# The scan's steps between whole tiles of the next group's projection: reordering TensorE's instructions in a decoder trunk kernel

## The chip, the cores and the metric

One NeuronCore of a Trainium2 chip runs the whole kernel in one launch. The metric is the device time of that launch in microseconds (us). TensorE is called PE below, VectorE DVE, ScalarE ACT, GpSimd POOL, and SyncE SP.

## The reference, cut to what matters

The kernel computes one inference step of a two-layer decoder trunk. Layer 0 mixes tokens with a Mamba-2 scan (SSD) over 512 prompt rows and 8 samples of 4 rows each (544 rows in all). Eight groups of four heads are scanned one after the other:

```python
u = h @ w_in_a[l]                                   # z, x, B, C, dt, memory queries
xbc, conv_new = causal_conv(u[..., D_INNER:D_INNER + CONV_DIM], conv_prev, conv_w, conv_b)
...
decay_ls = jnp.exp(jnp.where(causal, seg, -jnp.inf))
cb = jnp.einsum('bclgn,bcsgn->bcgls', Cc, Bc)
y_diag = jnp.einsum('bcgrls,bcsgrp->bclgrp', cb[:, :, :, None] * decay_ls, xd)
states = jnp.einsum('bclgn,bclgrp->bcgrpn', Bc, xd * decay_end[..., None])
final, prev = lax.scan(step, init, (chunk_decay, states))
y_off = jnp.einsum('bclgn,bcgrpn->bclgrp', Cc, prev) * jnp.exp(acum)[..., None]
y = y_diag + y_off                                  # then + d_skip * x, gated by silu(z)
```

Everything else (four SwiGLU halves, the attentions, the norms, the shared keys and values) is as in the kernel before and is untouched.

## The kernel before, in words

All weights are streamed from HBM in pieces of 512 KB. ACT copies each piece into a rounded high part `whi` (L557) and DVE subtracts to get a low part `wlo` (L1528); PE then forms three products for each block.

**The projection of a group** (`Dense` "ssd") has six tiles of 128 columns, j = 0 to 5: B, C, two tiles of x, two tiles of the gate z. Each tile is computed in two halves of 272 rows: `half(g, j, h)` is 24 matmuls at L1236 into PSUM bank h (0 or 1). There are only these two banks for it, so `half(g, j, h)` first waits (semaphores `pf0`, `pf1`) until ACT has read the same half of the tile before. For tiles 0 to 3 ACT reads it in `conv_in(g, ti)`: L793 copies bank 0 into `pre`, L795 and L796 copy bank 1, then L557 splits a weight piece and L800, L801 begin the convolution that DVE carries on (`conv`, L1760, L1762). For tiles 4 and 5 ACT reads it in `gate` (L818), the first of which waits for `group_end`, which DVE signals when it has finished the group before.

**The scan of a group** is `period(g)`, one on each engine. The first and the last period are written out; the six between are three passes of a hardware loop of two periods. Each engine takes its instructions strictly in the order in which they are written. PE's period begins with `half` of its own tiles 4 and 5 and a set of transposes and small products, the last of which is L1340. Between the remaining steps stand the halves of tiles 0 to 3 of the following group, called `ahead(j, h)`. In the last period `ahead` does nothing. The steps are:

- `spread(h)` (L1274), h = 0 to 3: one matmul that spreads head h's running decay over all partitions of PSUM bank 2. ACT's `decay(h)` reads it (L844 a copy, L847 an exponential); DVE's `seg(h)` (L1871, L1873) subtracts into `Lh`; POOL multiplies `Eh` (L2200); ACT's `pair_decay(h)` (L851, L852) takes the exponential of `Lh`; DVE's `masked(h)` (L1878, L1879) multiplies by the causal product. `spread(h)` for h > 0 waits until `decay(h - 1)` has read the bank.
- the small spread for the sample rows (L1347, signal `bcs_ready`), and the chunk states (L1355).
- `state_rows(q)` (L1283), transposes of the old states, read by ACT (L856).
- `heads(p)` (L1297, L1299, L1301), the output of two heads; it needs `masked` and POOL's product for both.
- the samples' old-state product (L1373, signal `yoff_ready`), `new_states(q)` (L1311) into banks 4 and 5, which DVE adds to the state (L1898 a product, L1902 the addition); `new_states(1)` waits until DVE has read what `new_states(0)` left.
- final transposes (L1380, L1383), read by ACT (L876) and DVE.

ACT's part of a period, after `decay(0)`, runs in this order:

```python
decay(1); pair_decay(1); ahead(1)
decay(2); pair_decay(2)
decay(3); state_rows(1); pair_decay(3)
ahead(2)
```

where ACT's `ahead(ti)` is `conv_in` of the following group. DVE's part is `seg(2)`, a weight split, `seg(3)`, `masked(2)`, `masked(3)`, `conv(ahead, 1)`, a weight split, the sample product (L1924), `new_states(0)`, `conv(ahead, 2)`, `new_states(1)`, the group's output (L1932 to L1943), `group_end`, and then in the next period a weight split, `conv(g, 3)` and the rest. (In the code these calls stand on lines of their own.)

Of the kernel before, what the change touches and what calls it, by code (L numbers as in the profile page):

```python
# [110 lines left out]
def gx(g, mul, add):  # L111


    return g * mul + add if isinstance(g, int) else g[0] * (2 * mul) + (g[1] * mul + add)


def following(g):
    return g + 1 if isinstance(g, int) else (g[0], g[1] + 1)
# [6 lines left out]
def periods(eng, body):  # L125


    body(0)
    with eng.Fori(0, NG // 2 - 1) as i:
        body((i, 1))  # L130
        body((i, 2))
    body(NG - 1, last=True)
# [26 lines left out]
def build_trunk(nc, A, O):  # L159
    with ExitStack() as ctx:  # L160
# [818 lines left out]
        def _(pe):  # L979
# [234 lines left out]
            for l in range(DEPTH):  # L1214
                ffn(l, 0)
                if l == 0:
# [10 lines left out]
                    def half(g, j, h):  # L1227


                        if h == 0:  # L1230
                            pe.wait_ge(s["w_lo"], gx(g, 6, d.u0 + j + 3))
                        pe.wait_ge((s["pf0"], s["pf1"])[h], gx(g, 6, j + 1))
                        slot = (d.u0 + j) % 2
                        for k in range(KD):
                            for w, x in ((whi, hH), (whi, hL), (wlo, hH)):
                                mm = pe.matmul(PS[:, h, 0:HT], w[:, slot, k * P:(k + 1) * P], x[:, k, h * HT:(h + 1) * HT],  # L1236
                                               start=k == 0 and w is whi and x is hH, stop=k == KD - 1 and w is wlo)
                        mm.then_inc((s["ph0"], s["w_mm"])[h], 1)
# [21 lines left out]
                    def period(g, last=False):  # L1260
# [4 lines left out]
                        def ahead(j, h):  # L1265
                            if not last:
                                half(following(g), j, h)

                        def spread(h):
                            if h == 0:  # L1270
                                pe.wait_ge(s["btok_ready"], gx(g, 1, 1))
                            else:
                                pe.wait_ge(s["bc_read"], gx(g, 4, h))
                            pe.matmul(PS[:, 2, :], selg[:, h:h + 1].to_broadcast([2 * NH, P]), acHL[:, 0:SEQ], start=True, stop=True).then_inc(s["bc_ready"], 1)  # L1274

                        def state_rows(q):
                            if q == 0:
                                pe.wait_ge(s["s0_in"], gx(g, 32, 32))
                                pe.wait_ge(s["xd_ready"], gx(g, 1, 1))
                            else:  # L1280
                                pe.wait_ge(s["s0t_evac"], gx(g, 2, 1))
                            for b in range(NB):
                                tr = pe.transpose(PS[:, 4 + b // 4, (b % 4) * P:(b % 4 + 1) * P], S0[:, q, b, :], ident)  # L1283
                            tr.then_inc(s["s0t_ready"], 1)

                        def heads(p):


                            pe.wait_ge(s["m_ready"], gx(g, 4, 2 * p + 2))
                            pe.wait_ge(s["c_ready"], gx(g, 4, 2 * p + 2))  # L1290
                            if p == 0:
                                pe.wait_ge(s["st_done"], gx(g, 1, 1))
                                pe.wait_ge(s["bcs_read"], gx(g, 1, 1))
                            pair = [(h * PD, slice((2 * p + h) * PD, (2 * p + h + 1) * PD), h) for h in range(2)]
                            for c in range(NCH):
                                for r, w, h in pair:
                                    pe.matmul(PS[r:r + PD, 6 + p, c * P:(c + 1) * P], xd[:, c, w], Lh[:, h, c * P:(c + 1) * P], start=True, stop=c == 0)  # L1297
                                for r, w, h in pair if c else ():
                                    pe.matmul(PS[r:r + PD, 6 + p, c * P:(c + 1) * P], ST[:, c - 1, w], Eh[:, h, c * P:(c + 1) * P], start=False, stop=True)  # L1299
                            for r, w, h in pair:  # L1300
                                pe.matmul(PS[r:r + PD, 3, 128 + p * NS:128 + (p + 1) * NS], xd[0:NS, NCH, w], Lh[0:NS, h, SEQ:T], start=True, stop=True).then_inc(s["y_used"], 1)  # L1301

                        def new_states(q):
                            if q == 0:
                                pe.wait_ge(s["s0t_evac"], gx(g, 2, 2))
                                pe.wait_ge(s["bz_ready"], gx(g, 1, 1))
                            else:
                                pe.wait_ge(s["news_read"], gx(g, 2, 2))
                            for k in range(2):
                                r = slice((2 * q + k) * NS, (2 * q + k + 1) * NS)  # L1310
                                mm = pe.matmul(PS[:, 4 + k, :], xdd[r, NCH, q * P:(q + 1) * P], BZ[r, :, :].rearrange("p b n -> p (b n)"), start=True, stop=True)  # L1311
                            mm.then_inc(s["news_ready"], 1)
# [26 lines left out]
                        for q in range(4):  # L1339
                            tr = pe.transpose(PS[0:27, 7, q * P:(q + 1) * P], cvn[:, q, 0:27], ident)  # L1340
                        tr.then_inc(s["cvt_ready"], 1)
                        ahead(0, 0)

                        spread(0)
                        pe.wait_ge(s["small_read"], gx(g, 1, 1))
                        for h in range(4):
                            mm = pe.matmul(PS[:, 3, h * NS:(h + 1) * NS], selg[:, h:h + 1].to_broadcast([2 * NH, P]), acHL[:, SEQ:T], start=True, stop=True)  # L1347
                        mm.then_inc(s["bcs_ready"], 1)
                        ahead(0, 1)

                        pe.wait_ge(s["xdd_ready"], gx(g, 1, 1))
                        pe.wait_ge(s["cbm_ready"], gx(g, 1, 1))
# [8 lines left out]
                        heads(0)  # L1361
                        spread(2)
                        ahead(2, 0)
                        spread(3)
                        state_rows(1)
                        ahead(2, 1)

                        pe.wait_ge(s["bc_read"], gx(g, 4, 4))
                        pe.wait_ge(s["s0t_evac"], gx(g, 2, 2))
# [3 lines left out]
                            mm = pe.matmul(PS[r:r + NS, 2, 0:256], CZ[:, b, :], S0T[:, b, :], start=b < 4, stop=b >= 4)  # L1373
                        mm.then_inc(s["yoff_ready"], 1)
                        new_states(0)
                        ahead(3, 0)
                        heads(1)
                        pe.wait_ge(s["yos_ready"], gx(g, 1, 1))
                        for q in range(2):
                            tr = pe.transpose(PS[:, 2, q * P:(q + 1) * P], ST[:, NCH - 1, q * P:(q + 1) * P], ident)  # L1380
# [2 lines left out]
                            tr = pe.transpose(PS[:, 3, 192 + q * P:192 + (q + 1) * P], yos[:, q * P:(q + 1) * P], ident)  # L1383
                        tr.then_inc(s["y_ready"], 1)
                        new_states(1)
                        ahead(3, 1)
                    periods(pe, period)
                    for h in range(2):
                        pe.wait_ge((s["pf0"], s["pf1"])[h], NG * 6 + 1)
# [924 lines left out]
```

## Time and profile before

| what | us |
|---|---|
| time before, median of 3 runs | 3270.42 |
| lowest and highest of them | 3264.65, 3271.12 |
| the profiled execution's own time | 3272.59 |
| its span, first to last instruction | 3270.9 |
| the seven periods that carry the following group's tiles, in it | 398.14 |

The profile is of one execution. Its rows give the start and length of instructions in us from the start of the span; a value in brackets at the end of a row of the timeline is the time for which the engine sat idle before that row, with what released it. The column PEclk is the share of its full clock that TensorE was granted: 1.00 is 2.4 GHz and 0.50 is 1.2 GHz.

### The profile page before, as it was taken

The page shows a single profiled execution, that of the slowest core. Times are in us where ns is not written, and L with a number is a line of the kernel's source. Part 1 is how long each engine was busy: PE and PEld are TensorE (multiplying, and loading weights), DVE is VectorE, ACT ScalarE, POOL GpSimd, SP SyncE. Part 2 cuts the span into 40 slices and gives each one's busy share as a digit, 9 for nine tenths or more (in the row PEclk, how much of TensorE's full clock was granted, in tenths as well). Part 3 has the DMA queues.
Part 4 walks back from the last instruction along what each step waited for, and adds up shares of the span by engine and source line. Part 5 has one row for each costly group of instructions (what it writes and reads, how often), then busy time and mean ns, then how long its engine had stood idle before and what let it go on. Part 6 is the DMA issues. An engine that isn't in the chain of part 4 may idle for free.

```text
span 3270.9 us, 55111 instructions
## 1 busy us (share of the span) xinstructions
PE 3029.4 (93%) x22232; PEld 2822.0 (86%) x22232; DVE 1471.1 (45%) x2111; ACT 1148.2 (35%) x1631; POOL 253.8 (8%) x388
## 2 busy tenths in 40 slices
PE   6999998999997979999999899999898689899996
PEld 5799997988896849899999689999896468899996
DVE  4544424787877134354432534432432332544423
ACT  3433322555554333243322323332213232333322
POOL 0000000122222110000000000000001120000000
PEclk9999999999998999999999899999999798999998
DMA  6433232242332342222322242322323411232321
GB/s 206 131 88 90 83 89 66 78 111 80 101 100 75 116 169 78 77 71 83 90 86 88 69 131 85 90 87 83 120 83 138 151 46 53 61 90 83 88 88 51
DMA packets 444958, 306.48 MB, mean 94 GB/s; under 512 B 12516, under 2 KB 415644, under 8 KB 444700
## 3 DMA queue, kind: packets, MB, share of 16 engines
q1 hardware_dynamic: 421780, 231.03, 24.5%
q0 software_dynamic: 19744, 69.48, 6.3%
q10 hardware_dynamic: 3328, 4.47, 0.4%
q8 instruction: 78, 1.28, 0.2%
q14 instruction: 28, 0.23, 0.0%
HBM read 282.73 MB, written 22.20 MB: 93 GB/s over the span
## 4 chain that ended last, share of the span: by engine, by line
PE 81%; DVE 10%; issue 3%; ACT 3%; DMA 2%; ACTq 0%; POOL 0%; SPq 0%; DVEq 0%; POOLq 0%
PE PS L986 60%; PE PS L1055 5%; PE PS L1236 4%; PE PS L1032 2%; DVE yT L1547 1%; DVE rb L1532 1%; PE PS L1128 1%; PE PS L1150 1%; PE PS L1418 1%; PE PS L1488 1%; DMA kvn<-kvs 1%; PE PS L1169 1%; DVE Lh L1871 1%; DVE wlo L1528 1%; DVE Lh L1873 1%
## 5 line engine op out<-in xcount | busy, mean ns | idle before, releaser
L1528 DVE TENSOR_TENSOR wlo<-raw,whi 128x1024 fp32r<-128x1024 f32 (+2 forms) x401 | 488.6, 1218 | 763.2 <-ACT whi L557 753.0
L986 PE MATMUL PS<-hH,whi 128*128 128x272 f32 x3280 | 682.1, 289 | 15.1 <-DVE hL L1543 7.6
L986 PE MATMUL PS<-hH,wlo 128*128 128x272 f32 x3280 | 681.0, 289 | 0.0
L986 PE MATMUL PS<-hL,whi 128*128 128x272 f32 x3280 | 678.1, 288 | 0.0
L557 ACT ACTIVATE whi<-raw 128x1024 fp32r<-128x1024 f32 (+2 forms) x401 | 412.8, 1029 | 624.8 <-PE PS L986 551.7
L986 PEld LDWEIGHTS PS<-hH,whi 128*128 128x128 f32 x3280 | 518.5, 189 | 17.8 <-issue 16.3
L986 PEld LDWEIGHTS PS<-hL,whi 128*128 128x128 f32 x3280 | 517.5, 189 | 0.0
L986 PEld LDWEIGHTS PS<-hH,wlo 128*128 128x128 f32 x3280 | 514.0, 190 | 0.0
L986 PE MATMUL PS<-H,whi 128*128 128x272 f32 x1984 | 411.4, 289 | 5.7 <-DVE L L1976 2.5
L986 PE MATMUL PS<-H,wlo 128*128 128x272 f32 x1984 | 412.0, 289 | 0.0
L986 PE MATMUL PS<-L,whi 128*128 128x272 f32 x1984 | 410.3, 288 | 0.0
L986 PEld LDWEIGHTS PS<-H,whi 128*128 128x128 f32 x1984 | 313.1, 189 | 6.3 <-issue 5.0
L986 PEld LDWEIGHTS PS<-L,whi 128*128 128x128 f32 x1984 | 312.9, 189 | 0.0
L986 PEld LDWEIGHTS PS<-H,wlo 128*128 128x128 f32 x1984 | 311.1, 190 | 0.0
L1236 PE MATMUL PS<-hH,whi 128*128 128x272 f32 x768 | 230.4, 300 | 7.2 <-issue 5.5
L1236 PE MATMUL PS<-hH,wlo 128*128 128x272 f32 x768 | 224.8, 293 | 0.0
L1236 PE MATMUL PS<-hL,whi 128*128 128x272 f32 x768 | 224.1, 292 | 0.0
L752 ACT ACTIVATE H<-prod 128x544 f32 x88 | 57.9, 658 | 398.3 <-DVE prod L1694 398.3
L1236 PEld LDWEIGHTS PS<-hH,whi 128*128 128x128 f32 x768 | 147.8, 192 | 21.7 <-issue 18.3
L748 ACT ACTIVATE sg<-sg 128x544 f32<-128x544 f32 x88 | 58.1, 660 | 268.1 <-DVE sg L1685 268.1
L1236 PEld LDWEIGHTS PS<-hL,whi 128*128 128x128 f32 x768 | 147.9, 193 | 0.0
L1236 PEld LDWEIGHTS PS<-hH,wlo 128*128 128x128 f32 x768 | 147.6, 192 | 0.0
(369 smaller groups left out, 3429.4 us busy)
## 6 DMA issues: line engine op xcount, KB each, us to landing
raw<-in_w_ffn_gu SPq DMA_DIRECT2D x176, 512.0 KB, 3.9
kvr<-in_cache_mem_kv POOLq DMA_DIRECT2D x32, 1024.0 KB, 8.7
raw<-in_w_in_a SPq DMA_DIRECT2D x57, 512.0 KB, 4.0
raw<-in_w_ffn_down SPq DMA_DIRECT2D x64, 448.0 KB, 3.8
rawm<-in_w_mem_kv SPq DMA_DIRECT2D x32, 512.0 KB, 4.7
raw<-in_w_ffn_down SPq DMA_DIRECT2D x32, 512.0 KB, 4.1
raw<-in_w_out_a SPq DMA_DIRECT2D x24, 512.0 KB, 3.9
raw<-in_w_in_b SPq DMA_DIRECT2D x20, 512.0 KB, 3.9
```

What stands on the lines that cost most here:

```text
L557: act.activation(whi[:, slot, 0:nk * P], src, ACT.Copy).then_inc(s["w_hi"], 1)
L748: act.activation(sg[:, b, :], sg[:, b, :], ACT.Silu).then_inc(s["silu_done"], 1)
L752: act.activation(H24[:, bass.ds(2 * i + b, 1), :], prod[:, b:b + 1, :], ACT.Copy).then_inc(s["mid_hi"], 1)
L986: mm = pe.matmul(PS[:, bank + h, 0:HT], w[:, slot, k * P:(k + 1) * P], x[:, h * HT:(h + 1) * HT], start=first and w is whi and x is hi_k, ...
L1032: mm = pe.matmul(PS[:, 4 + h, 0:HT], ones, sq[:, h * HT:(h + 1) * HT], start=start, stop=stop)
L1055: mm = pe.matmul(PS[:, bank, :], x[:, 2 * q + kk, t0:t0 + P], w[:, (d.u0 + q) % 2, kk * 512:(kk + 1) * 512], start=q == 0 and kk == 0 and ...
L1128: mm = pe.matmul(PS[:, 4 + 2 * (h % 2) + r // 2, (r % 2) * NM:(r % 2 + 1) * NM], q[:, 2 * h + k, r * P:(r + 1) * P], KT[(2 * h + k) // 4][ ...
L1150: mm = pe.matmul(PS[:, 2 + k, :], kvr[:, 1, t, (2 * h + k) * P:(2 * h + k + 1) * P], PT[:, t, :], start=t == 0, stop=t == 1)
L1169: tr = pe.transpose(PS[:, pairs[st % 3] + j // 2, (j % 2) * 256 + t * P:(j % 2) * 256 + (t + 1) * P], kvr[:, idx % 4, st % 2, c:c + P], ident)
L1236: mm = pe.matmul(PS[:, h, 0:HT], w[:, slot, k * P:(k + 1) * P], x[:, k, h * HT:(h + 1) * HT], start=k == 0 and w is whi and x is hH, stop= ...
L1418: mm = pe.matmul(PS[:, g, 0:n_], M1[:, 12 + g * QH + h, i * P:(i + 1) * P], KTd[:, 2 * g + h // 2, first * P:(i + 1) * P], start=True, sto ...
L1528: dve.tensor_tensor(wlo[:, slot, 0:nk * P], src, whi[:, slot, 0:nk * P].bitcast(F32), ALU.subtract).then_inc(s["w_lo"], 1)
```

## The change

Only PE's order of instructions in `period` is changed. No instruction is added, removed or resized, and no wait or signal is altered; each moves with its step.

```diff
                         tr.then_inc(s["cvt_ready"], 1)
+                        spread(0)
                         ahead(0, 0)
-
-                        spread(0)
+                        ahead(0, 1)
                         pe.wait_ge(s["small_read"], gx(g, 1, 1))
                         for h in range(4):
                             mm = pe.matmul(PS[:, 3, h * NS:(h + 1) * NS], selg[:, h:h + 1].to_broadcast([2 * NH, P]), acHL[:, SEQ:T], start=True, stop=True)
                         mm.then_inc(s["bcs_ready"], 1)
-                        ahead(0, 1)
...
                         heads(0)
                         spread(2)
                         ahead(2, 0)
+                        ahead(2, 1)
                         spread(3)
                         state_rows(1)
-                        ahead(2, 1)
+                        ahead(3, 0)
...
                         mm.then_inc(s["yoff_ready"], 1)
                         new_states(0)
-                        ahead(3, 0)
                         heads(1)
+                        ahead(3, 1)
                         pe.wait_ge(s["yos_ready"], gx(g, 1, 1))
...
                         new_states(1)
-                        ahead(3, 1)
```

The order of PE from `spread(2)` on is therefore, before: `ahead(2,0)`, `spread(3)`, `state_rows(1)`, `ahead(2,1)`, sample product, `new_states(0)`, `ahead(3,0)`, `heads(1)`, final transposes, `new_states(1)`, `ahead(3,1)`. After: `ahead(2,0)`, `ahead(2,1)`, `spread(3)`, `state_rows(1)`, `ahead(3,0)`, sample product, `new_states(0)`, `heads(1)`, `ahead(3,1)`, final transposes, `new_states(1)`.

## Rows read from the trace of the kernel before

**Rows 1.** The page: shares of the chain that ended last.

```profile
PE 81%; DVE 10%; issue 3%; ACT 3%; DMA 2%; ACTq 0%; POOL 0%; SPq 0%; DVEq 0%; POOLq 0%
```

**Rows 2.** Busy time in stretches, L1340 to L1340: two of the seven periods.

```profile
core 0: us, PE busy (x) PEld busy (x) DVE busy (x) ACT busy (x) POOL busy (x), PEclk, DMA share, GB/s
...
682.31:737.80 55.49, 54.59 (x448) 49.30 (x446) 44.89 (x98) 28.53 (x57) 15.52 (x26) 1.00 0.37 99
737.80:798.33 60.53, 57.18 (x448) 51.93 (x446) 47.59 (x106) 30.50 (x60) 15.26 (x26) 0.94 0.34 92
```

**Rows 3.** All waits of PE, 600 to 1000 us: total, times, longest.

```profile
PE PS L1236 <- issue: 5.5, 2, 2.8
PE PS L1311 <- DVE S L1902: 3.4, 6, 0.6
PE PS L1236 <- ACT sz L818: 1.0, 4, 0.3
```

**Rows 4.** Timeline of PE in the second of the seven periods.

```profile
685.86 0.49 PE L1274 MATMUL PS<-acHL,selg 64*128 64x512 f32 x1
...
701.39 0.39 PE L1236 MATMUL PS<-hH,whi 128*128 128x272 f32 x1
...
704.61 0.49 PE L1274 MATMUL PS<-acHL,selg 64*128 64x512 f32 x1
...
705.88 0.37 PE L1236 MATMUL PS<-hH,whi 128*128 128x272 f32 x1
...
709.05 1.07 PE L1373 MATMUL PS<-S0T,CZ 128*32 128x256 f32 x16
...
711.11 0.39 PE L1236 MATMUL PS<-hH,whi 128*128 128x272 f32 x1
...
714.32 0.66 PE L1297 MATMUL PS<-Lh,xd 128*64 128x128 f32 x8
...
717.53 1.13 PE L1311 MATMUL PS<-BZ,xdd 32*128 32x512 f32 x4 [0.64 <-DVE S L1902]
...
718.59 0.39 PE L1236 MATMUL PS<-hH,whi 128*128 128x272 f32 x1
...
731.25 0.39 PE L1236 MATMUL PS<-hH,whi 128*128 128x272 f32 x1 [0.26 <-ACT sz L818]
```

**Rows 5.** Timeline of ACT in the same period, and one row of the next.

```profile
686.39 0.60 ACT L844 ACTIVATE bcS<-PS 128x512 f32<-128x512 f32 x1 [1.24 <-PE PS L1274]
...
705.61 0.57 ACT L844 ACTIVATE bcS<-PS 128x512 f32<-128x512 f32 x1
...
708.88 0.23 ACT L851 ACTIVATE Lh<-Lh 32x32 f32<-32x32 f32 x1 [1.31 <-DVE Lh L1873]
...
709.53 0.37 ACT L793 ACTIVATE pre<-PS 128x272 f32<-128x272 f32 x1
...
738.10 0.58 ACT L832 ACTIVATE btok<-PS 128x512 f32<-128x512 f32 x1
```

**Rows 6.** Timeline of DVE in the same period.

```profile
691.68 0.43 DVE L1883 COPY ST<-PS 128x256 f32<-128x256 f32 x1 [2.02 <-PE PS L1355]
...
706.69 1.37 DVE L1871 TENSOR_SCALAR Lh<-bcsS,tokg 32x32 f32<-32x32 f32 x1 [0.64 <-ACT Eh L847]
...
714.58 0.42 DVE L1924 TENSOR_TENSOR tmpS<-PS,EASg 128x256 f32<-128x256 f32 x1
...
720.11 1.22 DVE L1898 TENSOR_TENSOR S<-S,cds 128x1024 f32<-128x1024 f32 x1
721.37 1.22 DVE L1902 TENSOR_TENSOR S<-S,PS 128x1024 f32<-128x1024 f32 x1
```

**Rows 7.** Busy time and clock in stretches after two gaps of PE.

```profile
780.05:783.40 3.35, 3.35 (x15) 3.35 (x16) 2.68 (x4) 2.68 (x4) 1.53 (x3) 0.50 0.69 201
...
786.10:795.05 8.95, 8.95 (x73) 8.95 (x73) 2.92 (x12) 2.54 (x5) 0.91 (x4) 1.00 0.80 211
...
1042.00:1045.50 3.50, 3.33 (x32) 3.00 (x32) 0.11 (x1) 0.00 (x0) 1.00 (x2) 0.50 0.05 12
```

**Rows 8.** Timeline of PE in the last period, which has no tiles ahead.

```profile
1042.17 1.12 PE L1297 MATMUL PS<-Lh,xd 128*64 128x128 f32 x8 [5.79 <-DVE Lh L1879]
```

## The prediction

> **What bounds the kernel now.** I began with the page's chain of work that ended last: four fifths of it is PE [rows 1]. Then I cut the scan stage into its periods, from one L1340 to the next. A period takes 55.5 us, and PE is busy for 54.6 of them, DVE for 44.9 and ACT for 28.5 [rows 2]. Five of the seven periods that carry the following group's tiles are like this (55.2 to 55.5 us); two, at the edges of the hardware loop, take 60.5. So PE bounds this stage, and DVE has 10 us to spare in a period, but only as a sum: its work depends on PE's steps in a fixed order. The table of PE's waits from 600 to 1000 us shows how little there is to win. PE waits only 10 us in 400: two gaps of 2.8 us that nothing visible releases, 0.6 us before `new_states(1)` in most periods, and 0.3 us before a half of tile 5 [rows 3]. The last tool is the timeline of one period on each of three engines, from which the step-by-step sums below are made [rows 4 to 6].
>
> **The early part of the period.** `spread(0)` moves ahead of `ahead(0,0)`, and `ahead(0,1)` ahead of the small spread. A half alone takes 3.22 us to the next step (701.39 to 704.61), and a half that follows a half takes 3.06 ((731.25 - 0.26 - 718.59 - 3.22) / 3) [rows 4]. Each of the two joins (tile 0, tile 2) may save up to the difference, 0.16 us: 0 to 2.2 us over seven periods; I take 1. Against that, `spread(0)` waits for ACT's copy L832. In the third period that copy ends at 738.68 [rows 5], and L1340, which starts at 737.80 [rows 2], is over 0.36 us later: 0.5 us of wait. Two other periods have 0.2 and 0.4 us, four have none, so 1.1 us together. DVE gets the small spread later by 3 us, but it waited 2.02 us for the chunk states anyway [rows 6], and those come at the same time as before; `decay(0)` is earlier. The early part sums to nothing.
>
> **`spread(3)` behind a whole tile.** This is the edit that costs. Take the second period. `spread(3)` started at 704.61; now it starts at 701.39 + 3.22 + 3.06 = 707.67 [rows 4]. ACT's L844 began 0.53 us after the start of its spread where it was waiting for it (685.86 to 686.39), so `decay(3)` starts at 708.20. It started at 705.61, since ACT had `pair_decay(2)` before it: the shift is 2.59 us [rows 4, 5]. All that follows on ACT and DVE hangs on it: DVE's `seg(3)` was already waiting for L847 (0.64 us idle), and ACT's `pair_decay(3)` was waiting for `seg(3)` (1.31 us idle) [rows 5, 6]. ACT is in order, and L793 of its `ahead(2)` stands behind `pair_decay(3)`. It moves from 709.53 to 712.12. This L793 is what frees bank 0 for `ahead(3,0)`.
>
> **`ahead(3,0)` brought forward.** PE now reaches `ahead(3,0)` right after `state_rows(1)`. From `spread(3)` to the half behind `state_rows(1)` took 1.27 us (704.61 to 705.88) [rows 4], so PE is there at 708.94. Bank 0 is free at 712.12 + 0.37 + 0.06 = 712.55. The 0.06 us is from the end of a reading (L818) to a half that waited for it, at 731.25. PE sits idle for 3.6 us in every period, with the sample product, `new_states(0)` and `heads(1)` queued behind the waiting half though their inputs are ready. Before, the half had 1.2 us of slack (709.90 to 711.11).
>
> **From there to the end of the period.** The half starts at 712.55 instead of 711.11. Then: half 3.22, sample product and `new_states(0)` 2.06 (709.05 to 711.11), `heads(1)` and final transposes 2.57 (714.32 to 717.53, less 0.64 idle), half 3.22, `new_states(1)` 1.06 (717.53 to 718.59) [rows 4]. The sum is 12.13, so `new_states(1)` ends at 724.68. PE's program of a period ended before at 718.59 + 3.22 = 721.81: 2.87 us later. What is late next is DVE. Its own line is 2.59 us late (L1924 at 717.2, L1898 of the second half done at 723.9), and its second L1902, which started at 721.37, now needs PE's end: about 724.75, or 3.38 us later [rows 6]. Everything up to the release of the last half of tile 5 (output, `group_end`, weight split, `conv(g,3)`, ACT's silu, gate) follows DVE without a gap that could absorb it: that half was already waiting 0.26 us at 731.25 [rows 4]. PE has one half less there now (`ahead(3,1)` stands before `new_states(1)`), so it can't set the time, and the period grows by 3.38 us. The 0.64 us wait at `new_states(1)` is gone, but inside this sum. In the two periods at the loop's edges PE was late by the gap of 2.8 us itself [rows 3], DVE's delay is covered, and the growth is PE's own 2.87.
>
> Sum without the clock: 5 x 3.38 + 2 x 2.87 = 22.6 us, plus 1.1, less 1: **22.7 us**. The bounds are 18 (joins save all, the ACT and DVE shift half a microsecond smaller) and 27 (half a microsecond more in each).
>
> **The clock.** A gap of 3.6 us is new to this part of the stage, and gaps cost more than themselves. After the gap of 2.8 us at 777.23 PE ran from 780.05 at a granted clock of 0.50, and at 1.00 again from 786.10 on [rows 7]: four halves took 15.0 us instead of 12.2, 2.8 us more. The other such gap was followed by the same. After 5.79 us of idleness at 1042.17 PE worked 3.3 us at 0.50, which costs about half of that, 1.7 us [rows 7, 8]. I found six gaps over 2.5 us in this stage, and all six were followed by 0.50; the gaps of 0.3 and 0.6 us were followed by none. So a period's new gap costs between 0 and 3.1 us more. As it is as long as those that did it, I take the middle of 1.7 and 3.1, 2.4 us, in six periods of seven: **14 us**, with 0 and 7 x 3.1 = 22 as ends. All of it lies on the path, because from 712.55 to `new_states(1)` PE is what the others wait for, with DVE's slack of 0.8 us (723.9 to 724.7) already used up. The last period has no tiles ahead and keeps its time.
>
> The Trainium skill's page "TensorE: Matmul & The Clock Gate", section on the HAM clock gate, states the rule behind this: the array's clock is halved after idleness and returns only after sustained work. The trace agrees, with 0.50 in every one of the six cases. By that rule this change is bad twice, once for the gap and once for what follows it; without it the sum would stay at 22.7.
>
> **The sum.** 22.7 + 14 = 36.7 us on the profiled execution's 3272.59. The median of the runs is 2.2 us below that one, so 3270.4 + 36.7 = **3307 us**.
>
> **Rivals.**
> 1. The gap comes but the clock holds in most periods, because no gap between 0.7 and 2.7 us stands in rows that carry tiles. Then 3270.4 + 22.7 = 3293 us.
> 2. The gap feeds on itself: the low clock stretches the halves of tile 3 in all seven periods at 3.1 us, and DVE's later release of the last gate leaves a second gap at the half of tile 5 with 1 to 2 us more in a period. 22.7 + 22 + 10 = 55: 3325 us. Against it: the stretch before that half is 9 us of unbroken halves.
> 3. The other sign: faster. If `ahead(3,0)` found bank 0 free, only the joins (up to 2.2 us) and the wait of 0.64 us at `new_states(1)`, in five periods, would be left, 5 us less: 3265 us. That is decided at one point: L793 must be done 3.6 us sooner than in my sum. One of two things would do it: ACT's `ahead(2)` not being held by `pair_decay(3)`, or `decay(3)` not needing the moved spread. The order in the code and the idle 1.31 and 0.64 us [rows 5, 6] speak against both.
> 4. No change to be seen: the 10 us in which DVE is not busy and the two gaps of 2.8 us take the delay up. The wait of 0.26 us at the end of the period says that they don't.
>
> **Chances.** My forecast, gap and low clock, 0.67; rival 1, 0.15; rival 2, 0.11; rival 3, 0.04; rival 4, 0.03. The likeliest case alone runs from 3299 to 3314. The range takes rival 1 in with its lower bound (3270 + 18 = 3288) and stops at 3318. Slower by over 0.2%, 0.93; within 0.2%, 0.03; faster by over 0.2%, 0.04. A difference of 0.2% (6.5 us) is about what a measurement of this kernel can tell from none, as the runs before lie within it.
>
> **What would show it.** In the profile after: (1) L793 of `ahead(2)` about 2.6 us later against L1340; (2) a new wait of PE at L1236, released by ACT's `pre` at L793, seven times, 3.6 us each, some 25 us in total; (3) the waits of L1311 on L1902 gone; (4) `spread(0)` waiting on `btok` for half a microsecond or less in three periods; (5) periods of 59 us without and 61 to 62 us with a low clock, and PEclk of 0.94 to 0.97 in most; (6) the stages before 627 and after 1025 us the same but shifted. It would be wrong if the wait at L1236 is shorter than 2.5 us or if the clock stays at 1.00 behind it.

## The result, and the profile after

The changed kernel takes 3311.78 us (median of 5 runs, 3295.27 to 3314.52) against 3269.16 us before (5 runs). The ratio is 1.0122 with a 95% interval of 1.0096 to 1.0147, so it is 1.2% slower. The profiled execution is the quickest of its runs: 3295.27 us, span 3293.5 us. That span is only 22.6 us over the one of before, though the seven periods alone are 36.6 us longer in it; what stands behind them was 12.1 us shorter in this execution (see after_again). A second set of five runs, taken later beside other kernels, gave 3305.07 us against 3265.29, ratio 1.0126 (1.0106 to 1.0146).

First the seven periods, from L1340 to L1340, in the kernel after (columns as in [rows 2]):

```profile
625.16:686.59 61.43, 57.51 (x448) 51.65 (x447) 44.93 (x99) 29.69 (x58) 15.55 (x26) 0.94 0.33 90
686.59:748.02 61.43, 57.57 (x448) 51.69 (x445) 44.75 (x100) 29.59 (x58) 15.50 (x26) 0.94 0.33 90
748.02:811.91 63.89, 57.38 (x447) 51.64 (x445) 46.48 (x106) 29.80 (x58) 15.28 (x26) 0.95 0.33 87
811.91:872.25 60.34, 56.48 (x448) 50.59 (x447) 43.51 (x96) 28.74 (x57) 15.51 (x26) 0.97 0.34 91
872.25:938.11 65.86, 59.29 (x447) 53.39 (x445) 47.22 (x106) 30.65 (x60) 16.52 (x26) 0.92 0.31 84
938.11:998.51 60.40, 56.54 (x448) 50.65 (x447) 43.52 (x96) 28.25 (x57) 15.52 (x26) 0.97 0.34 91
998.51:1059.92 61.41, 56.68 (x448) 50.72 (x445) 44.30 (x95) 29.94 (x59) 16.44 (x26) 0.97 0.31 82
sum 434.76, PE 401.46 PEld 360.33 DVE 314.70 ACT 206.67 POOL 110.31; mean PE 57.35 PEld 51.48 DVE 44.96 ACT 29.52 POOL 15.76
```

They take 434.8 us where they took 398.1: 36.6 us more. The third and the fifth are called the edge periods below, since PE jumps back to the start of its hardware loop in them; the other five are the plain periods. A plain period takes 60.3 to 61.4 us instead of 55.5, and the granted clock, 1.00 in the plain periods before [rows 2], is below 1.00 in every one of the seven.

All waits of PE in the same stretch of the kernel after:

```profile
PE PS L1236 <- ACT pre L793: 23.6, 7, 3.5
PE PS L1236 <- issue: 6.0, 4, 2.4
PE PS L1236 <- ACT sz L818: 1.8, 5, 0.4
PE PS L1274 <- ACT btok L832: 1.1, 2, 0.8
PE PS L1236 <- DVE wlo L1527: 0.6, 4, 0.2
```

The first row did not exist in [rows 3]: seven waits, 3.4 us each, for the copy that frees bank 0. The waits at L1311 are gone.

Then the timeline of the second period in the kernel after, PE first, then ACT, then DVE. It begins at 686.59 where the one of before began at 682.31, so 4.28 us come off for a comparison with [rows 4 to 6]. (The change takes one line out of the code, so DVE's lines have numbers that are lower by one.)

```profile
705.63 0.50 PE L1274 MATMUL PS<-acHL,selg 64*128 64x512 f32 x1
...
712.28 0.50 PE L1274 MATMUL PS<-acHL,selg 64*128 64x512 f32 x1
...
717.17 0.59 PE L1236 MATMUL PS<-hH,whi 128*128 128x272 f32 x1 [3.36 <-ACT pre L793]
722.72 1.07 PE L1373 MATMUL PS<-S0T,CZ 128*32 128x256 f32 x16
...
730.34 1.13 PE L1311 MATMUL PS<-BZ,xdd 32*128 32x512 f32 x4
...
741.47 0.39 PE L1236 MATMUL PS<-hH,whi 128*128 128x272 f32 x1 [0.34 <-ACT sz L818]
```

```profile
712.82 0.60 ACT L844 ACTIVATE bcS<-PS 128x512 f32<-128x512 f32 x1 [2.45 <-PE PS L1274]
...
713.84 1.02 ACT L856 ACTIVATE S0T<-PS 128x1024 f32<-128x1024 f32 x1
...
716.09 0.23 ACT L851 ACTIVATE Lh<-Lh 32x32 f32<-32x32 f32 x1 [1.22 <-DVE Lh L1872]
...
716.74 0.37 ACT L793 ACTIVATE pre<-PS 128x272 f32<-128x272 f32 x1
```

```profile
713.94 1.34 DVE L1870 TENSOR_SCALAR Lh<-bcsS,tokg 32x32 f32<-32x32 f32 x1 [3.22 <-ACT Eh L847]
...
723.86 0.42 DVE L1923 TENSOR_TENSOR tmpS<-PS,EASg 128x256 f32<-128x256 f32 x1 [1.99 <-PE PS L1373]
...
731.59 1.22 DVE L1901 TENSOR_TENSOR S<-S,PS 128x1024 f32<-128x1024 f32 x1 [0.96 <-PE PS L1311]
```

Read from top to bottom, `decay(3)` (L844) now waits 2.45 us for its spread, `seg(3)` waits 3.22 us for that (0.64 before), L793 starts 712.46 on the clock of before (709.53 before), and PE waits 3.36 us for it. L793 is 2.93 us later, where 2.59 was predicted; the early part of the change explains 0.3 of it (p1_early). The moved line delays `state_rows(1)` together with `spread(3)`, and no run parts the two. That it is the spread shows in ACT's row L851: ACT had read the state rows (L856) by 714.86 and then waited 1.22 us for DVE's `seg(3)`. The half behind the wait takes 5.55 us, 717.17 to 722.72, where a half took 3.22. The granted clock explains that (columns as in [rows 2]):

```profile
713.81:717.17 3.36, 0.00 (x1) 0.01 (x1) 3.12 (x9) 2.14 (x6) 1.26 (x1) 0.77 0.10 29
717.17:722.40 5.23, 5.23 (x23) 5.23 (x24) 4.47 (x9) 2.23 (x5) 0.87 (x2) 0.50 0.00 0
722.40:730.00 7.60, 7.60 (x81) 5.90 (x81) 5.95 (x10) 0.00 (x0) 0.94 (x1) 1.00 0.39 108
```

The clock falls to 0.50 within the gap and comes back 5.2 us after PE has begun again. Both of DVE's steps now wait for PE, 1.99 us at the sample product and 0.96 us at the second addition.

### The profile page after: what moved, and what is told of

It is laid out like the page before. It is cut to its first block, busy times and chain, and to the rows that moved or that the text cites. A ratio compares the mean times of both kernels' runs of the same rounds, so it can differ in the third digit from the quotient of the medians.

```text
span 3293.5 us, 55111 instructions
## 1 busy us (share of the span) xinstructions
PE 3031.5 (92%) x22232; PEld 2825.4 (86%) x22232; DVE 1465.8 (45%) x2111; ACT 1148.9 (35%) x1631; POOL 255.9 (8%) x388
## 4 chain that ended last, share of the span: by engine, by line
PE 85%; DVE 7%; DMA 3%; ACT 2%; issue 2%; ACTq 0%; SPq 0%; POOL 0%; DVEq 0%; POOLq 0%
PE PS L986 60%; PE PS L1236 8%; PE PS L1055 5%; PE PS L1032 2%; DVE yT L1546 1%; DVE rb L1531 1%; PE PS L1128 1%; PE PS L1150 1%; PE PS L1417 1%; DMA raw<-in_w_in_a 1%; PE PS L1169 1%; DMA kvn<-kvs 1%; DMA kvr<-in_cache_mem_kv 1%; DVE xT L1561 1%; PE PS L1196 1%
## 5 line engine op out<-in xcount | busy, mean ns | idle before, releaser
L1236 PE MATMUL PS<-hH,whi 128*128 128x272 f32 x768 | 234.7, 306 | 31.2 <-ACT pre L793 23.6
```

## The experiments

The seven periods were cut out of each in the same way. The columns are the median of the runs, its ratio to the kernel before (95% interval), the seven periods in its profile (398.1 before), and the second period with its granted clock.

| kernel | us | ratio | seven periods | second period, clock |
|---|---|---|---|---|
| p1_early | 3270.7 | 1.0007 (0.9994 to 1.0020) | 400.7 | 55.89, 1.00 |
| p2_middle | 3292.3 | 1.0080 (1.0063 to 1.0096) | 423.9 | 60.16, 0.94 |
| p3_end | 3265.5 | 0.9993 (0.9979 to 1.0007) | 390.7 | 55.50, 1.00 |
| fill_gap | 3286.6 | 1.0057 (1.0041 to 1.0073) | 417.6 | 59.15, 1.00 |
| bank_first | 3285.2 | 1.0048 (1.0030 to 1.0066) | 412.9 | 58.48, 1.00 |
| spread_back | 3271.2 | 1.0012 (0.9997 to 1.0026) | 402.2 | 56.54, 1.00 |
| early_end | 3268.6 | 0.9995 (0.9982 to 1.0008) | 396.2 | 55.89, 1.00 |
| unroll_before | 3258.6 | 0.9972 (0.9958 to 0.9987) | 388.8 | 55.47, 1.00 |
| after_again | 3305.1 | 1.0126 (1.0106 to 1.0146) | 437.0 | 61.61, 0.94 |
| join_only | 3290.4 | 1.0070 (1.0052 to 1.0088) | 412.9 | 58.04, 1.00 |
| p2_fill | 3284.3 | 1.0047 (1.0029 to 1.0064) | 410.7 | 58.09, 1.00 |
| mid_end | 3307.6 | 1.0126 (1.0106 to 1.0146) | 434.0 | 60.21, 0.97 |

The first eight were timed against 3267.8 to 3268.0 us, the last four against 3265.3.

**p1_early: the first part alone.**

```diff
+                        spread(0)
                         ahead(0, 0)
-                        spread(0)
+                        ahead(0, 1)
...
                         mm.then_inc(s["bcs_ready"], 1)
-                        ahead(0, 1)
```

> The kernel before with the first part of the change alone: spread(0) ahead of both halves of tile 0, the small spread behind them. Theory A (the cost lies in spread(3) coming late): nothing here. The seven periods take 398 us as before, within 1.5 us (about 1 us saved by the join, about 1 us of wait of spread(0) for ACT's copy L832 in three periods). Rival B (the small spread arriving 3 us later holds DVE up): DVE's chunk states (L1883) start up to 1 us later, and the periods grow by 7 us in all. Time: A within 2 us of before, B 7 us more.

Measured: 2.6 us more in the seven periods, the runs within noise. Neither was right. DVE isn't held up; PE itself needs 0.4 us more in a period, at a clock of 1.00. From L1340 to the chunk states it takes 7.74 us (682.95 to 690.69) instead of 7.44 (682.31 to 689.75), which is 0.3 of the 0.4 us. First the rows of before, then those of p1_early:

```profile
682.31 0.60 PE L1340 MATMUL PS<-con,cvn 128*27 128x128 f32 x4
682.67 0.37 PE L1236 MATMUL PS<-hH,whi 128*128 128x272 f32 x1
...
686.19 0.51 PE L1347 MATMUL PS<-acHL,selg 64*128 64x32 f32 x4
686.63 0.40 PE L1236 MATMUL PS<-hH,whi 128*128 128x272 f32 x1
...
689.75 0.81 PE L1355 MATMUL PS<-xdd,btok 128*128 128x256 f32 x3
```

```profile
682.95 0.60 PE L1340 MATMUL PS<-con,cvn 128*27 128x128 f32 x4
683.48 0.49 PE L1274 MATMUL PS<-acHL,selg 64*128 64x512 f32 x1
683.90 0.40 PE L1236 MATMUL PS<-hH,whi 128*128 128x272 f32 x1
...
690.15 0.61 PE L1347 MATMUL PS<-acHL,selg 64*128 64x32 f32 x4
690.69 1.99 PE L1354 MATMUL PS<-xdd,btok 128*128 128x256 f32 x8
```

The transposes are followed by the spread after 0.53 us, where they were followed by a half after 0.36. The spread is followed by a half after 0.42, where the small spread came after 0.33 (685.86 [rows 4] to 686.19). The small spread is followed by the states after 0.54, where a half came after 0.44. So the three small steps take 0.36 us more in this order, and the two halves save 0.06 us. Why the small steps take longer isn't shown.

**p2_middle: the middle part alone.**

```diff
                         ahead(2, 0)
+                        ahead(2, 1)
                         spread(3)
                         state_rows(1)
-                        ahead(2, 1)
+                        ahead(3, 0)
...
                         new_states(0)
-                        ahead(3, 0)
                         heads(1)
```

> The kernel before with the middle part alone: both halves of tile 2 ahead of spread(3), ahead(3,0) right behind state_rows(1), ahead(3,1) left at the end of the period. Theory A: it carries the whole cost. PE waits 3.5 us at L1236 for ACT's L793 seven times (24 us), periods without a low clock grow by 2.8 us (2.6 from DVE's own delay, 2.87 on PE), the low clock adds some 12 to 16 us as in the full change: seven periods of 430 us, time 30 to 36 us over before. Rival C (the move of ahead(3,1) ahead of the last steps carries a good part): under 25 us here.

Measured: 24.5 us more, 25.8 in the seven periods. PE's wait is there in full (23.6 us, seven times). So this part alone makes the wait, but not the whole loss of 36.6. The 30 to 36 us that I expected were wrong, and by its own number (under 25 us here) Rival C is as good as my theory.

**p3_end: the last part alone.**

```diff
                         heads(1)
+                        ahead(3, 1)
...
                         new_states(1)
-                        ahead(3, 1)
```

> The kernel before with the last part alone: ahead(3,1) between heads(1) and the final transposes. Theory A: new_states(1) ends at 721.2 where it ended at 718.6 in the second period, DVE's second addition (721.37) just doesn't notice, PE's wait of 0.64 us at L1311 is gone, its wait at tile 5 grows from 0.3 to 0.9 us, so the five plain periods keep 55.5 us and the two at the loop's edges save 0.6 us each: 0 to -2 us. Rival C (later new_states(1) delays DVE, group_end and the gates): 1 to 2.6 us per plain period, 5 to 13 us more.

Measured: the plain periods as before (55.50), as expected. The two periods at the loop's edges take 56.6 and 56.9 us instead of 60.5, much more than 0.6 us better:

```profile
776.23 1.13 PE L1311 MATMUL PS<-BZ,xdd 32*128 32x512 f32 x4
778.78 0.38 PE L1236 MATMUL PS<-hH,whi 128*128 128x272 f32 x1 [1.42 <-issue]
781.72 0.39 PE L1236 MATMUL PS<-hL,whi 128*128 128x272 f32 x1 [0.67 <-issue]
```

The gap of 2.82 us has become two, of 1.42 and 0.67 us, and the clock stays at 1.00 (0.94 before [rows 2]). The time of the runs shows only 2 us of the 7.5, and that within noise.

**fill_gap: the whole change, with work in the gap.** The kernel has work added whose result is overwritten; `conv` and scan are as in the kernel after.

```diff
                         state_rows(1)
+                        if not last:
+                            for k in range(24):
+                                pe.matmul(PS[:, 7, 0:HT], hH[:, k % KD, 0:P], hH[:, k % KD, 0:HT], start=True, stop=True)
                         ahead(3, 0)
```

> The kernel after with 24 matmuls of the size of a half (3.05 us) between state_rows(1) and ahead(3,0), written to PSUM bank 7, which nobody uses there; their result is overwritten. So PE is busy where it sat idle, and nothing else changes. Theory A with the clock as a cost of its own (14 us): the half of tile 3 starts when it did, PEclk stays at 1.00 in the five plain periods, these take 58.9 us instead of 60.4 to 61.4, the seven periods together 421 us instead of 435, and the time falls by 10 to 15 us against the kernel after in spite of 168 more matmuls. Rival D (the low clock is covered by other waits): no change against the kernel after, or slower.

Measured: with 168 more matmuls the seven periods take 417.6 us, 17.2 less than the kernel after (19.5 less than its second profile). By the medians the kernel is 18.8 us over before, where the kernel after is 42.6 and 39.8 over it. The profiled execution doesn't show this as a whole: its span of 3293.6 us is that of the kernel after (3293.5), because it is the slowest of its six runs and the other is the quickest of its five. In the second period of this kernel:

```profile
711.85 3.22 PE L1368 MATMUL PS<-hH 128*128 128x272 f32 x24
715.50 0.39 PE L1236 MATMUL PS<-hH,whi 128*128 128x272 f32 x1 [0.42 <-ACT pre L793]
...
718.70 1.07 PE L1376 MATMUL PS<-S0T,CZ 128*32 128x256 f32 x16
```

The half behind the gap takes 3.20 us, not 5.55. It has begun no sooner than without the filling. The low clock is a cost of its own, and rival D falls. The filling doesn't hold the clock everywhere: the third period has 0.97 (61.66 us), with a gap of 2.1 us at the jump of the loop.

**bank_first: the whole change, with the bank freed early.** ACT's `conv_in` is cut in two, `conv_copy` with L793 and `conv_rest`.

```diff
                         pair_decay(2)
+                        ahead(2, (0,))
                         decay(3)
                         state_rows(1)
                         pair_decay(3)
-                        ahead(2)
+                        ahead(2, (1,))
```

> The kernel after, with ACT's copy L793 of tile 2 (the one that frees bank 0) moved ahead of decay(3), the rest of conv_in left where it is. Theory A (the bound is the chain spread(3), decay(3), seg(3), pair_decay(3), conv(1) and the rest of DVE's line; the wait for the bank is only where PE first feels it): the wait of 3.4 us at L1236 on L793 goes, new_states(1) ends 3.5 us sooner, but DVE's own line is still 2.6 us late, PE waits about 3 us more at the half of tile 5 for ACT's L818 in the plain periods, and these take 58.1 us; the two edge periods gain most. 14 to 20 us over before without a low clock, more if the clock falls in the moved gap. Rival E (the bank is the cause): all 24 us of waits and the low clock are gone, and the time is that of before or up to 4 us less.

Measured: 17.2 us over before, and the plain periods take 58.2 to 58.5 us at a clock of 1.00 (three of them) and 59.3 to 59.4 at 0.97 (two), where 58.1 was expected. Rival E falls: with the wait for the bank gone, 15 of the 36.6 us in the seven periods remain. All waits over 2 us of PE there, with the line numbers of this kernel (L1243 is the half, L1534 DVE's weight split that follows `group_end`):

```profile
PE PS L1243 <- DVE wlo L1534: 13.7, 5, 2.8
PE PS L1243 <- issue: 6.1, 3, 2.9
```

The wait has moved to the next place where PE needs DVE, the first half of tile 5. I had named ACT's L818 for it; it is the weight split a little before it on DVE's line.

**spread_back: the whole change, with `spread(3)` and `state_rows(1)` early.**

```diff
                         ahead(2, 0)
-                        ahead(2, 1)
                         spread(3)
                         state_rows(1)
+                        ahead(2, 1)
                         ahead(3, 0)
```

> The kernel after with spread(3) and state_rows(1) put back between the two halves of tile 2; ahead(3,0) directly behind ahead(2,1), all the rest as after. Theory A: ACT's L793 is as early as before, PE waits 0.9 us at L1236 for it, no low clock follows in the plain periods, new_states(1) ends 0.8 us later than DVE would want it, so the plain periods take 56.3 us: 4 to 6 us over before, 30 us or more under the kernel after.

Measured: 3.2 us over before, ratio 1.0012, which is within noise; the kernel after is 42.6 and 39.8 over before. One line of the edit holds nearly all of the loss. PE waits 0.8 to 0.9 us for L793, seven times, and the plain periods take 56.5 us at 1.00. The expected 56.3 lacked the 0.4 us of the first part, which more than covers the difference.

**early_end: the first and the last part together.** The diffs of p1_early and p3_end.

> The kernel before with the first and the last part of the change and without the middle one. Theory A: the parts add up, 0 to -3 us against before. If the parts interact, more than 3 us either way.

Measured: no difference that the runs can show (0.9995), 396.2 us in the seven periods. The sum of the two parts alone is 393.3.

**unroll_before: PE's loop written out.**

```diff
-                    periods(pe, period)
+                    for g in range(NG):
+                        period(g, last=g == NG - 1)
```

> The kernel before with PE's six middle periods written out instead of three passes of a hardware loop of two; the other engines keep the loop. Asks what the gaps of 2.8 us are that nothing visible releases. Theory F (they belong to PE's jump back to the start of the loop): both gaps go, the low clock behind them goes, the two edge periods fall from 60.5 to 55.5 us, 8 to 10 us less in all. Rival G (PE waits there for something of ACT's or DVE's loop, or for the fetching of instructions at any place): the gaps stay or move, time as before.

Measured: 9.4 us less than before, 0.9972 (0.9958 to 0.9987). The two edge periods take 55.84 and 55.81 us instead of 60.53 and 60.48, PE waits for nothing but L1311 (3.9 us) and L818 (1.9 us), and no period has a low clock. The gaps belong to PE's jump back; what PE does in them isn't shown. This kernel is quicker than both.

**after_again: the kernel after once more.**

> The kernel after once more, beside the three below on one chip. The seven periods took 434.8 us in its one profile and the stages behind them were 12 us shorter than in the profile of before, which shows there a low clock for 48 us between 2533 and 2730 us where before shows 72. Theory A with the clock as chance of phase: the seven periods take 430 to 440 us again, and the time of the runs 38 to 44 us over before, with the stages behind scattering by 10 us and more between profiles. Rival H (the stages behind do gain from the change): they are again 12 us shorter.

Measured: 437.0 us in the seven periods, 39.8 us over before by the medians. The stages behind took 2232.2 us, and 2233.6 in the first profile, against 2245.7 in the one of before. So the prediction's sixth sign (these stages keep their time) didn't come. By these three alone rival H would hold, and mid_end fits them with 2234.5. But kernels with the same code there scatter as widely: 2249.9 us in p3_end, 2238.3 in unroll_before. Whether any of it hangs on the change stays open; the medians of the runs, 42.6 and 39.8 us over before, don't show a gain there.

**join_only: one line moved.**

```diff
                         ahead(2, 0)
+                        ahead(2, 1)
                         spread(3)
                         state_rows(1)
-                        ahead(2, 1)
```

> The kernel before with one line moved: ahead(2,1) ahead of spread(3) and state_rows(1), ahead(3,0) left behind new_states(0), ahead(3,1) at the end. Theory A: spread(3) is 3.06 us later, so DVE and ACT are 2.6 us late as in the full change; PE's wait is cut into pieces (0.4 us at the sample product, 1.1 us at the half of tile 3, 1.7 us at new_states(1)), none long enough for the clock to fall. Plain periods of 58.1 us: 16 to 20 us over before, all at a clock of 1.00 in the plain periods. Rival E (the bank is the cause, the late spread is not): 58.1 is not reached, 0 to 8 us over before.

Measured in the profile: plain periods of 58.03 us at 1.00, where 58.1 was expected, with PE's wait in pieces:

```profile
PE PS L1311 <- DVE S L1902: 11.9, 7, 1.8
PE PS L1236 <- issue: 7.3, 4, 2.8
PE PS L1373 <- ACT S0T L856: 6.7, 6, 1.1
```

Rival E falls again: the bank is waited for only 0.2 us in all, and 14.7 us are lost all the same. The piece at the sample product is longer than I had it, because ACT's reading of the state rows is late too. The time of the runs, 25 us over before (17 to 29 by the interval), is above the 16 to 20 expected and above what its profiled execution shows (span 3284.0, 13 us over that of before); I can't say where the difference lies.

Its edge periods hold something that the prediction didn't expect. The gap at the jump of the loop is there, and the clock stays at 1.00 behind it:

```profile
787.01 0.39 PE L1236 MATMUL PS<-hH,whi 128*128 128x272 f32 x1 [2.83 <-issue]
```

```profile
742.17:803.59 61.42, 54.95 (x447) 49.33 (x446) 47.42 (x106) 30.79 (x60) 15.29 (x26) 1.00 0.33 90
```

A gap of 2.82 us was followed by 0.50 in the kernel before [rows 7]. So the length of a gap of this size doesn't settle what the clock does behind it.

**p2_fill: the middle part with work in the gap.** The diffs of p2_middle and fill_gap.

> The middle part alone (p2_middle) with the 24 filling matmuls of fill_gap in its gap. Theory A: with the clock held the plain periods take 58.1 to 58.3 us where they took 59.1 to 60.4: some 8 us less than p2_middle. So the low clock costs about half here of what it costs in the kernel after, because the half that stands behind new_states(1) here is not on DVE's path. Rival D: no change against p2_middle.

Measured: plain periods of 58.09 us at 1.00; 410.7 us in the seven periods, 13 less than p2_middle. The medians are 8.0 us apart, or 5.5 when each is taken against the before beside it (24.5 and 19.0 us over). The size of the plain period was right. Whether the low clock costs more here than the 8 us that I gave it stays open: the profiles say 13, the runs 5.5 to 8.

**mid_end: the middle and the last part.** The diffs of p2_middle and p3_end.

> The middle and the last part of the change without the first. Apart they measured +24.5 us (p2_middle) and -2.3 us (p3_end) against before, the whole change +42.6. If the two parts interact as I now think (with ahead(3,1) ahead of new_states(1), DVE's second addition waits for PE, so every microsecond of low clock reaches the path): 34 to 40 us over before, seven periods of 432 us. If the first part is what interacts: 20 to 26 us over before.

Measured: 42.4 us over before, 434.0 in the seven periods. So it is these two that interact, not the first part. At an equal clock of 0.97 a plain period takes 59.1 to 59.3 us in p2_middle and 60.0 to 60.2 here; at 0.94 it takes 60.2 to 60.4 there and 61.0 to 61.3 here. The edge periods take 65.2 us here at a clock of 0.90, against 63.2 at 0.95 and 62.6 at 0.97.

## Why the prediction was right, step by step

**The late spread.** Predicted: ACT and DVE 2.59 us late from `decay(3)` on. Shown: where the clock is held and `new_states(1)` doesn't wait behind a half, the plain period is 58.04 (join_only) or 58.09 (p2_fill), 2.6 us over 55.49. PE's waits are in quite different places in these two and in bank_first, and the stage takes 412.9, 410.7 and 412.9 us. That is what a delay of DVE's line looks like. How closely the three sums agree is in part chance, as bank_first has a low clock in four periods and the other two in none.

**The gap at `ahead(3,0)`.** Predicted 3.6 us, seven times; measured 3.4. Predicted for the sum of these waits about 25 us, measured 23.6. The wait alone isn't the loss: taking it away (bank_first) gives back 21.8 us in the seven periods, about what the low clock (17.2) and the part below (0.7 in each of five periods) make together.

**`new_states(1)` behind a half.** Predicted: DVE's second addition 3.38 us late instead of 2.59, 0.8 us more. With the clock held, fill_gap's plain period is 59.15, p2_fill's 58.09: 1.06 us. If the parts add up, 0.4 of it is the first part's (p1_early) and 0.7 this.

**The early part.** This step failed, by a small size: joins were to save 1 us in all and `spread(0)` to wait 1.1 us. The wait came (1.1 us in all, in two periods), but the join saves only 0.06 us and the small steps lose 0.36; the early part costs 2.6 us (p1_early).

**The edges of the loop.** This one failed too: 2.87 us more were given to each, with the gap of 2.8 us and its low clock taken as fixed. With a half ahead of the last steps the gap at the edge is split (p3_end), and with the filling the two edge periods take 61.66 us (clock 0.97) and 60.15 (1.00) instead of 60.53 and 60.48 (both 0.94), not 2.87 us more each. This goes the other way than the error of the early part and is larger: with the filling the seven periods grow by 19.4 us (fill_gap), 22.7 predicted.

**The clock.** Predicted 14 us, with 22 as an end. The filling took away 17.2 us of the first profile and 19.5 of the second. I had spared one gap of seven; all seven were followed by a low clock, in both profiles. The price of 2.4 us was not too low: in the plain periods the kernel after is 1.2 to 2.3 us above fill_gap, and 2.3 to 2.7 in its second profile. The rest of the 17.2 comes from the edge periods (2.2 and 5.7 us), where a low clock that stood behind the jump of the loop went as well. Another count, an estimate from the periods' rows, multiplies each period's length by what its PEclk lacks to 1.00: 7 us before, 21 and 23 in the two profiles after, so 14 and 16 us more. The 14 us were read from one place that I had read too high: after the gap of before, four halves took 14.84 us (780.05 to 794.89), not 15.0, and without a gap they take 12.2 to 12.4, so the low clock there cost 2.4 to 2.6 us and not 2.8. For the upper price of 3.1 us no row was shown. The Trainium skill's rule ("TensorE: Matmul & The Clock Gate", section on the HAM clock gate) is borne out by the filling: with PE kept at work the clock stays at 1.00 in six of the seven periods.

**The total.** 36.7 us predicted; 36.6 and 38.9 in the seven periods, 42.6 and 39.8 by the medians. The steps of the mechanism are right, but that the first sum agrees to 0.1 us is luck: measured by fill_gap, the part without the clock is 3.3 us smaller than predicted and the clock's part 3.2 us larger. Of the rivals, 1 (the clock holds) would have been 3293 and fell by the granted clocks of 0.92 to 0.97; 2 was right that all seven gaps are followed by a low clock, but its second gap at the half of tile 5 fell by the wait there, 0.4 us at most; 3 and 4 fell by the gap itself.

## What to carry to other kernels

Where engines run fixed orders in step, a small instruction that starts a chain on the others can be worth more than an unbroken run on the bound engine, as the spread of 0.5 us was here: ask of every block put ahead of it which chain starts later by the length of that block, and follow that chain to the buffer that it frees. A wait in the profile shows where the delay is felt first, not where it arises; remove the wait alone, and it can reappear at the next meeting point, as it did in bank_first. And when a new gap on TensorE is as long as the 3.4 us here, count the low clock behind it as a term of its own; it can be tested by filling the gap with work that nobody needs.

## What the runs showed of the hardware that I had not expected

- TensorE ran 168 matmuls more (fill_gap) and the kernel became quicker than the one without them, 18.8 us over before against 39.8 and 42.6, with a clock of 1.00 in six of its seven periods where the other has 0.92 to 0.97.
- The jump back of TensorE's loop of two periods costs a gap of 2.7 to 2.8 us in the kernel before, and with the low clock behind it 4.7 us in a period (60.5 against 55.8). Written out, both are gone (unroll_before, 9.4 us). With other steps at the jump the gap is split, and the clock holds (p3_end).
- In the seven periods of all fourteen profiles every gap of PE of 3.4 us was followed by a clock of 0.50 (28 of 28), but of the gaps of 2.0 to 3.0 us only 15 of 26; join_only has one of 2.8 us with 1.00 behind it.
- Three small steps of PE took 1.49 us to what follows them in one order and 1.13 in another, with the same work (p1_early). What makes the difference is open.
